# v stored in 256-byte pieces and loaded as whole rows, GpSimd's biased sums spread over the projections, and the prompts' squares all on ScalarE

### What is the reference?

```python
def token_mixer(h, s0_f, s0_b, grid_w, lp):
    z = h @ lp['w_in'] + lp['b_in']                      # u_a | u_b | g_a | g_b
    y_f, sf = s5_direction(u_a, s0_f, ...)               # a diagonal scan forward
    y_b, sb = s5_direction(u_a, s0_b, ..., reverse=True) # and one backward
    v = jax.nn.gelu(y_f + y_b)
    v = v * jax.nn.sigmoid(v @ lp['w_glu'] + lp['b_glu'])
    ya = v @ lp['w_proj_a']
    yb = pool_mix(u_b, ...) @ lp['w_proj_b']
    merged = jax.nn.sigmoid(g_a) * ya + jax.nn.sigmoid(g_b) * yb
    return merged @ lp['w_out'] + lp['b_out'], sf, sb

def trunk_layer(x, mod, s0_f, s0_b, grid_w, lp):
    h = layer_norm(x) * (1.0 + mod[:, 1]) + mod[:, 0]
    tm, sf, sb = token_mixer(h, s0_f, s0_b, grid_w, lp)
    x = layer_norm(DEEPNORM_ALPHA * x + mod[:, 2] * tm, lp['ln1_g'], lp['ln1_b'])
    h2 = layer_norm(x) * (1.0 + mod[:, 4]) + mod[:, 3]
    f = jnp.square(jax.nn.relu(h2 @ lp['w_mlp1'] + lp['b_mlp1'])) @ lp['w_mlp2'] + lp['b_mlp2']
    x = layer_norm(DEEPNORM_ALPHA * x + mod[:, 5] * f, lp['ln2_g'], lp['ln2_b'])
    return x, sf, sb
```

### What does the change do?

Three parts.

1. v. A group block of v is stored by eight DMAs with runs of 256 bytes, four issued by ScalarE and four by the sync engine, and loaded by one DMA of whole rows (2,048 bytes per partition). Before, one DMA stored it and eight loaded it. The prompts' v is now loaded by GpSimd alone, the samples' by the sync engine alone; ScalarE loads none.
2. GpSimd's sums `xj + gb1` of the prompts were eight in a row after the weight tile (0, "pb", 3); now two each are made after four tiles, each waiting for a step of VectorE's `mgT`. The sums `xf + gb2` were in two groups of four after `w2` tiles 3 and 4, and are now all eight, from row block 0 on, after tile 3.
3. In the prompts' `w1` VectorE squared every fourth piece (16 of 64) and made one scan step per piece; now ScalarE squares all 64, VectorE does nothing but the scan steps 44 to 127 in one go, and `keep` copies each third piece.

```diff
@@ KEEP_AT
-           ("w1", 6): (11,), ("w1", 10): (12,), ("w1", 14): (13,), ...
-           ("w1", 62): (25,), ("w1", 64): (26, 27, 28, 29, 30, 31)}
+           **{("w1", 3 * b - 27): (b,) for b in range(11, 31)}, ("w1", 64): (31,)}
@@ sp()
-        def load_v(hf, gb):
-            e.wait_ge(v_out[gb % 2], 16 * (4 * hf + gb // 2 + 1))
-            v = dr.v[hf, gb].rearrange("(j h) g n -> g h j n", h=16)
-            for gl in range(8):
-                ld(vT[hf][16 * gl:16 * gl + 16, gb, :].rearrange("p (j n) -> p j n", j=8), v[gl], v_in)
+        def store_v(hf, gb):
+            for g4 in range(2):
+                e.wait_ge(*free_at("Y", hf, 2 * gb + g4))
+            v = dr.v[hf, gb].rearrange("(g h) j n -> j h g n", h=16)
+            for j in range(4, 8):
+                ld(v[j], Yg[hf][gb % len(Yg[hf])][16 * j:16 * j + 16], v_out[gb % 2])
+
+        def load_v(gb):
+            e.wait_ge(v_out[gb % 2], 128 * (4 + gb // 2 + 1))
+            ld(vT[1][:, gb, :], dr.v[1, gb].rearrange("p j n -> p (j n)"), v_in)
...
-            if gb % 2 == 1:
-                load_v(0, gb - 1)
+            store_v(0, gb)
...
                 for gb in range(8):
                     load_y(1, gb)
+                    if gb:
+                        store_v(1, gb - 1)
+                store_v(1, 7)
                 e.wait_ge(w2_tile, 4)
-                for gb in range(0, 8, 2):
-                    load_v(1, gb)
+                for gb in range(8):
+                    load_v(gb)
                 e.wait_ge(w2_tile, 5)
                 ld(hTr[1][:], dr.hs, hs_in)
...
@@ pool()
+        def load_v(gb):
+            e.wait_ge(v_out[gb % 2], 128 * (gb // 2 + 1))
+            e.dma_start(out=vT[0][:, gb, :], in_=dr.v[0, gb].rearrange("p j n -> p (j n)")).then_inc(v_in_q, 16)
...
-        for gb in range(1, 8, 2):
-            load_v(0, gb)
+        for gb in range(8):
+            load_v(gb)
...
+        row = 0
         for i in range(tile_no["ada", 6] + 1, tile_no[0, "w2", 7] + 1):
             load_to(i + 1)
-            if i == tile_no[0, "pb", 3]:
-                add_bias(0, xj, gb1, 0, gb1_in, 16, xa1_made, 0, 8)
+            for key, steps in (((0, "pb", 2), (4, 5)), ((0, "pb", 3), (8, 9)), (("ada", 9), (11, 12)), ((0, "out", 0), (14, 15))):
+                if i == tile_no[key]:
+                    for step in steps:
+                        e.wait_ge(mg_step, step)
+                        add_bias(0, xj, gb1, 0, gb1_in, 16, xa1_made, row, row + 1)
+                        row += 1
             if i == tile_no[0, "w2", 3]:
-                add_bias(0, xf, gb2, 1, g2_in, 32, xa2_made, 4, 8)
-            if i == tile_no[0, "w2", 4]:
-                add_bias(0, xf, gb2, 1, g2_in, 32, xa2_made, 0, 4)
+                add_bias(0, xf, gb2, 1, g2_in, 32, xa2_made, 0, 8)
@@ act()
-                e.dma_start(out=dr.v[hf, gb], in_=Yt[:]).then_inc(v_out[gb % 2], 16)
+                v = dr.v[hf, gb].rearrange("(g h) j n -> j h g n", h=16)
+                for j in range(4):
+                    e.dma_start(out=v[j], in_=Yt[16 * j:16 * j + 16]).then_inc(v_out[gb % 2], 16)
...
-                if hf == 0 and it % 4 > 0:
+                if hf == 0 and it > 0:
                     squared(0, it - 1)
                 keep(("w1", it))
+            if hf == 0:
+                squared(0, 63)
             keep(("w1", 64))
...
-                e.wait_ge(w2_tile, 4)
-                for gb in range(1, 8, 2):
-                    load_v(1, gb)
@@ dve()
-            for it in range(16 * hf, 64):
-                m, th = w1_order(hf)[it]
-                if hf == 1 or it % 4 == 3:
-                    e.wait_ge(*free_at("w1", hf, it))
-                    r = rl[hf][it % 4]
+            if hf == 0:
+                scan_steps(44, 128)
+            else:
+                for it in range(16, 64):
+                    m, th = w1_order(1)[it]
+                    e.wait_ge(*free_at("w1", 1, it))
+                    r = rl[1][it % 4]
                     e.tensor_tensor(out=hid[:, m, th * 512:(th + 1) * 512], in0=r[:], in1=r[:], op=ALU.mult).then_inc(hid_made, 1)
-                if hf == 0:
-                    scan_steps(44 + it, 45 + it)
-            if hf == 0:
-                scan_steps(108, 128)
```

More of the change, by code:

```diff
@@ L583, in sp @@
         for i in range(2):
-            e.wait_ge(v_out[i], 64)
+            e.wait_ge(v_out[i], 512)
         def store_y(hf, tb):
@@ L645, in sp @@
             if hf == 0:
-                e.wait_ge(hid_made, 16)
-                e.wait_ge(hid_made_a, 48)
+                e.wait_ge(hid_made_a, 64)
             ld(ln2g[:], dr.ln2[0].partition_broadcast(128), ln2_in)
@@ L1009, in pe @@
             h = (hT[0], hTr[1])[hf]
-            e.wait_ge(v_in, (512, 512 + 1024)[hf])
-            e.wait_ge(v_in_q, 512)
+            e.wait_ge(*((v_in_q, 128), (v_in, 128))[hf])
             for w in range(2):
@@ L1076, in pe @@
             w1(16 * hf, 64)
-            e.wait_ge(hid_made, (16, 64)[hf])
-            e.wait_ge(hid_made_a, (48, 64)[hf])
+            if hf == 1:
+                e.wait_ge(hid_made, 48)
+            e.wait_ge(hid_made_a, (64, 80)[hf])
             for w in range(2):
@@ L1206, in keep_s @@
             copy(ZS[:, :, blk], RS[:, s0:s0 + 4].rearrange("p s r g -> p r g s")).then_inc(kept_s, 1)
[L1208 to L1212, removed]
         def y(hf, lo=0, hi=8):
@@ L1217, in y @@
                 if before >= 0:
-                    e.wait_ge(v_out[before % 2], 16 * (4 * hf + before // 2 + 1))
+                    e.wait_ge(v_out[before % 2], 128 * (4 * hf + before // 2 + 1))
                 Yt = Yg[hf][gb % len(Yg[hf])]
@@ L1363, in rl_free @@
             if hf == 1:
-                return (hid_made_a, 48 + it - 3) if it < 20 else (hid_made, it - 3)
-            return (hid_made, it // 4) if it % 4 == 3 else (hid_made_a, 3 * (it // 4 - 1) + it % 4 + 1)
+                return (hid_made_a, 64 + it - 3) if it < 20 else (hid_made, it - 19)
+            return (hid_made_a, it - 3)
         def w1(hf, it):
@@ L1833, in dve @@
                     if w == 0:
-                        e.wait_ge(xa2_made, 8 * hf + (tb - 4 if tb >= 4 else tb + 4) + 1)
+                        e.wait_ge(xa2_made, 8 * hf + (tb if hf == 0 else (tb + 4) % 8) + 1)
                     if 8 * w + tb >= 2:
```

### What did one profiled run look like?

How to read it: one execution, slowest core, us unless ns; L and a number is a source line. 1 busy time by engine, 2 the same in 40 slices (tenths; PEclk the granted TensorE clock), 3 DMA queues, 4 the chain that set the end, 5 groups by cost and what they waited for, 6 DMA issues and landing times.

```text
span 1388.5 us, 20453 instructions; the slowest of 8 cores (1370.8 to 1388.5 us)
## 1 busy us (share of the span) xinstructions
PE 1046.6 (75%) x6581; PEld 546.1 (39%) x6666; DVE 795.7 (57%) x1468; ACT 489.4 (35%) x693; POOL 310.3 (22%) x332
## 2 busy tenths in 40 slices
PE   0377358567799697659994979808999768999994
PEld 0354244255544243344441435403443334444442
DVE  7894677730466969846778411517237873452266
ACT  4365476252432121267762101106121157330000
POOL 2553746903101500000022000100005320022000
PEclk9999579755699899779997999958999979999997
DMA  9846664899685468546433373894743523753415
GB/s 206 177 124 187 144 143 114 192 204 262 174 171 91 81 118 206 137 118 167 86 67 107 83 183 114 161 271 92 161 90 64 122 88 132 129 88 107 91 31 91
DMA packets 87656, 186.50 MB, mean 134 GB/s; under 512 B 44224, under 2 KB 50176, under 8 KB 79104
## 3 DMA queue, kind: packets, MB, share of 16 engines
q0 software_dynamic: 16320, 77.38, 32.3%
q1 hardware_dynamic: 57376, 91.11, 22.9%
q10 hardware_dynamic: 13856, 16.72, 3.6%
HBM read 219.29 MB, written 40.08 MB: 187 GB/s over the span
## 4 chain that ended last, share of the span: by engine, by line
PE 51%; DVE 20%; DMA 10%; issue 9%; ACT 4%; ACTq 3%; SPq 2%; DVEq 1%; POOLq 0%
PE psum L808 28%; PE psum L1099 8%; PE psum L1088 4%; DMA s5wS<-u 3%; PE psum L1019 3%; ACTq L1212 2%; DMA s5wP<-u 2%; PE psum L802 2%; DVE T1S L1710 2%; DMA Cm<-cmat 2%; SPq L475 2%; DMA vT<-v 1%; DVE psum L1656 1%; DVE xj L1499 1%; DVE T1P L1653 1%
## 5 line engine op out<-in xcount | busy, mean ns | idle before, releaser
L808 PE MATMUL psum<-h2T,wring 128*128 128x512 bf16 x1002 | 219.8, 379 | 4.5 <-ACT h2T L1137 3.5
L1099 PE MATMUL psum<-wring,hid 128*128 128x512 bf16 x750 | 171.5, 389 | 22.8 <-DVE hid L1821 20.8
L808 PEld LDWEIGHTS psum<-h2T,wring 128*128 128x128 bf16 x1024 | 100.1, 98 | 123.6 <-issue 3.4
L1099 PEld LDWEIGHTS psum<-wring,hid 128*128 128x128 bf16 x768 | 75.9, 100 | 115.9 <-issue 30.9
L1372 ACT ACTIVATE rl<-psum,bias 128x512 f32<-128x512 f32 x128 | 87.2, 684 | 83.1 <-PE psum L808 77.7
L1837 DVE TENSOR_TENSOR rl<-psum,gate 128x512 f32<-128x512 f32 x32 | 22.1, 691 | 148.2 <-PE psum L1099 127.4
L1821 DVE TENSOR_TENSOR hid<-rl 128x512 bf16<-128x512 f32 x64 | 63.9, 1008 | 73.5 <-ACT rl L1372 73.5
L666 POOL DMA_DIRECT2D wring<-w x32 | 17.1, 535 | 396.2 <-PE psum L808 253.5
L808 PE MATMUL psum<-hTP,wring 128*128 128x512 bf16 x368 | 92.6, 397 | 7.5 <-ACT ZS L1119 2.9
L1019 PE MATMUL psum<-vT,wring 128*128 128x512 bf16 x256 | 58.5, 393 | 36.9 <-DMA vT<-v 36.9
L808 PE MATMUL psum<-hTr,wring 128*128 128x512 bf16 x251 | 62.7, 392 | 5.8 <-issue 5.6
(11 more groups left out here) (212 smaller groups left out, 2005.0 us busy)
## 6 DMA issues: line engine op xcount, KB each, us to landing
wring<-w POOLq DMA_DIRECT2D x32, 1024.0 KB, 9.1
wring<-w_ada POOLq DMA_DIRECT2D x12, 1024.0 KB, 16.3
xsl<-xin SPq DMA_DIRECT2D x16, 512.0 KB, 9.6
xj<-xin SPq DMA_DIRECT2D x128, 64.0 KB, 4.1
x1s<-xj SPq DMA_DIRECT2D x16, 512.0 KB, 2.8
xf<-x1s SPq DMA_DIRECT2D x16, 512.0 KB, 9.3
yout<-xf SPq DMA_DIRECT2D x128, 64.0 KB, 2.0
wy<-WYb ACTq DMA_DIRECT2D x16, 256.0 KB, 3.7
```

Source lines behind the costliest of these rows:

```text
L808: t = e.matmul(b[:], lhsT=wv[:, k, cols], rhs=rhs[:, k, ts], start=(k == 0), stop=(k == nk - 1))
L1099: t = e.matmul(b[:], lhsT=hid[:, 8 * ks + k, tb * 128:(tb + 1) * 128], rhs=wv[:, k, :], start=(ks == 0 and k == 0), stop=(ks == 3 and k == 7))
```

### How fast was the old version?

| | us |
|---|---|
| median of 3 runs | 1393.39 (1388.74 to 1394.97) |
| the profiled execution's own time | 1389.55 |
| its span on the slowest core | 1388.5 (all cores 1370.8 to 1388.5) |
| busy on that core: TensorE, VectorE, ScalarE, GpSimd | 1046.6, 795.7, 489.4, 310.3 |
| mean granted TensorE clock | 0.873 |

### Did it help?

The edit saved 3.4% of the run time.

The change took the kernel from 1393.29 us to 1346.53 us (medians of 4 runs each). The ratio to the kernel before is 0.9659, with a 95% interval of 0.9611 to 0.9708: 47 us less, against 54 us forecast.

The account below looks back on a forecast made before the run. TensorE was taken to set the pace through most of the program, idling at three places the change acts on. 36 - 4 + 12 + 7 = 51 us, plus about 3 for slow-clock matmuls: 1393 - 54 = 1339 us, range 1322 to 1358.

Parts of the forecast that it names:

- The reason given for that wait: Before the samples' GLU: TensorE waits 36.88 us for v because ScalarE still issues 29 loads taking 35.80 us.
- The argument for "not faster": Samples' v: traffic sets the 36.88 us wait, v stays late, about 1395 us; chances same 0.03, slower 0.02.
- The spread `xj` sums: Prompts' projections: TensorE lost 10.93 us to eight sums; spreading hides most, second output weight tile lands late; net 7 us.
- The prompts' v was counted as 0: Prompts' v: gains 256-byte stores where it loses 256-byte loads, so no gain or loss was counted.
- The 3 us for matmuls at the slow clock: After TensorE's pauses: about 3 us of slow-clock matmuls saved, added to the sum of 51 us.
- the first term: Samples' GLU: v there before TensorE needs it, 36 us off, 4 us given back for transfers in a shorter stretch.
- the second term: Prompts' second MLP product: squares on ScalarE end most of an 18.33 us wait; begins near 736, not 747.87: 12 us.

### Why the prediction came out in range, and what it had wrong

The main cause of the 47 us: the change made the samples' v, the scan's output that goes through DRAM, cheaper to bring in at a moment when the DMA engines are busy with other transfers. With v's old stores and loads alone put back the kernel took 1368.84 us, 25 us more than with the whole change, and TensorE's wait before the samples' GLU rose from 12.27 to 42.12 us on the slowest core. The rest of the 47 us comes from GpSimd's sums and from the scan. With the sums alone put back the kernel took 18 us more, with the squares alone put back 12 us more. Each of these differences is uncertain by 7 to 8 us, so that their sum, 55 us, is not told apart from the 47 measured. An overlap is plausible, but not shown by a run: the last two parts both act on VectorE's scan in the prompts' MLP, and with either of them put back TensorE stands there, for 9.75 us before the second product or for 14.95 us within it.

- The samples' GLU was to begin 36 us sooner, less 4 us for transfers squeezed together. The term was mis-sized: the wait shrank by 24.6 us (36.88 to 12.27), and 12.27 us were left where the forecast leaves about 5. The loads of gate and projection weights and of h, the input of the gates and projections, were in flight at the same time, and the share of the DMA engines was 1.00 to 1.02 while v was on its way. With those transfers held back until v had landed, TensorE waited for v on no core and the kernel took 1330.13 us.
- The reason given for that wait, that ScalarE has 29 loads left to issue for 35.80 us, took a symptom for the cause. Before the change those issues ended at 918.85 us and v had landed only 17.8 us later, so they filled only about half of the wait. With v loaded in as many pieces, from the same engines, but in whole rows, 29 issues took 20.34 us and the wait was 18.7 us, not 42. With the old 256-byte pieces and the other transfers held back, 30 of ScalarE's issues took 16.73 us in place of 35.87, the wait was 2.90 us, and one execution took 1331.65 us. So the issues were long because of the 256-byte pieces and the other transfers in flight, and not by themselves. The argument for "not faster", that traffic sets the wait, thus named the true limit. It erred in the step after: among the other transfers whole rows still got through much sooner than 256-byte runs (18.7 us of wait against 42).
- The second MLP product of the prompts was to begin 12 us sooner against the end of the first; it was 15.1 us (from 18.33 us of waiting to 3.21). The size was nearly right and the credit was wrong. The prediction saw that GpSimd's sums held VectorE up for 9.60 us, but gave the gain to the squares on ScalarE. With VectorE squaring again, the product still began after a wait of only 2.45 us. What had held the last squares up was GpSimd's `xf` sums: put back, four of them stopped VectorE for 9.49 us and TensorE waited 9.75 us on the slowest core, 14.5 us in the mean of the eight (15.2 before the change). The squares on ScalarE, with the scan in one go, are worth their 12 us elsewhere. They let the scan end at 725 us and not at 769, so that VectorE can empty the second product's banks in time; otherwise TensorE waits 14.95 us for one. That the size came out nearly right is luck: the estimate was made for another cause.
- The spread `xj` sums were to gain 7 us net; the first MLP product began 6.5 us sooner (619.08 to 612.59). Here the chain of reasons held: TensorE reached the output product 13.6 us earlier and lost 8.52 us of it to the second output weight tile, queued on GpSimd behind the last pair of sums. Some 1.5 us more arise between the output product and the MLP and were not followed up.
- The prompts' v was counted as 0: their GLU began at 369.30 us before and 369.24 after.
- The 3 us for matmuls at the slow clock, for which the prediction names no row, did not appear in the sum. At the start of the second MLP product the gain is there: its first 4.2 us had a granted clock of 0.56 before, and its first 4.7 us one of 1.00 after. Yet from its start to the GLU, less the wait for v, the product took 151.9 us before and 151.8 us after; in its 50 us with most of the samples' y the clock was 0.86 before and 0.80 after. The samples' GLU took 30.70 us before and 30.09 us after. A pause of 12.27 us is left ahead of it, and the clock of about its first 10 us was 0.67 before and 0.74 after.

The 54 us forecast against 47 measured is thus mainly the first term, 7.4 us too large, and the 3 us for the clock; the second term gives back 3 us.

GpSimd's sums stop VectorE's scan in several of these traces. The kernel before, in the prompts' projections, beside eight sums of 18.45 us in all:

```profile
452.61 18.81 DVE L1710 TENSOR_TENSOR T1S<-T1S,T2S 128x128 f32<-128x128 f32 x1
```

One operation that otherwise takes 0.29 us took 18.81 us, and with the sums put back one took 9.49 us beside four of 9.28 us in all. Beside eight sums in the kernel where VectorE squares again, one operation got through with each sum, at 2.25 to 2.44 us; why the scan is stopped for a whole block in one case and for one sum at a time in the other is open. The Trainium skill, page "SBUF — State Buffer", section "Who interferes with whom", says that the two engines share a port pair, that only one of them can have it at a time, and that a VectorE operation with both inputs in SBUF contends with a GpSimd instruction that reads SBUF. The traces agree with that: `T1S`, `T2S` and the sums' inputs all lie in SBUF.

The sync engine's loads of v did not escape the weights that GpSimd loads: the eight loads took a median of 12.4 us to land beside those weights and h, and 5.2 us when these were held back. The Trainium skill, page "DMA: Bandwidth & Descriptors", section "Rules for kernel authors", says that spreading DMAs over issuing engines does not help their bandwidth, because all run on the same 16 DMA engines and interleave. The two runs agree with that.

### What carries over to other kernels?

When an engine waits for a small transfer, look at what else is in flight before you count issues. Where the DMA share of the stretch is near 1, try holding back prefetches that nobody needs yet: it gave 14 us more here, beyond the change. Cutting a block of GpSimd sums apart can give back what TensorE lost to it, but the DMAs queued behind the sums on the same engine are delayed as well (8.52 us here). When several parts of a change touch one stage, credit them only after each has been put back alone.

### What did the runs show of the hardware that was not expected?

- The time of an issue is not a constant of the engine that issues: 30 issues of v's 32 KB pieces on ScalarE took 35.87 us beside the loads of weights and h and 16.73 us with these held back, 1.20 against 0.56 us each. In pieces of whole rows, 29 took 20.34 us beside the same loads, 0.70 us each.
- The runs' size hardly mattered once the other transfers were held: kernels with 256-byte loads and with whole-row loads took 1331.65 us (one execution) and 1330.13 us with the same hold. The hold covered both h and the gate and projection weights; which of them does more harm was not tried, nor was it tried with the prompts' v.
